# One decoder layer on eight cores: the first tile of x loaded ahead of the branch, a bank of its own for the state product, the gate's sums gathered, the gap projections in three parts of a step, and other token ranges

## The edit

Five things. (1) Ahead of the branch, the ScalarE queue loads the first prefix tile of x (a new input `x0`, 16 blocks, float32, 4 MB) and the GpSimd queue loads the first weight block. The sum of squares of this tile is now formed column-wise by TensorE with a matrix of ones, from squares that ScalarE and VectorE make, and the 16 blocks are scaled by VectorE (10) and GpSimd (6); its token-major rows are no longer read. Eight weight blocks are asked for at once, ahead of this work. Core 0, which has no prefix, loads `x0` too (zeros) and waits for it before its norm. (2) In the SSD stage the state product of a chunk is written to bank 7 and no longer to the bank of the C-state product, and waits for the previous state addition in place of VectorE's read of that bank. (3) The squares for the gate's norm keep 12 buffers, and the four matmuls that sum them run together at the step's start, one or two steps later, in alternating banks. (4) A step's fills are dealt in three parts: one among the transposes, four among the decay products, the rest among the chunks (in the last group, 1 and 2 and the rest), and the z fills are spread evenly, so that the last group keeps more of them. (5) The token ranges: core 7 goes from 808 to 776 own columns with 7416 in place of 7384 before them; cores 0 to 6 go from 1296, 1200, 1125, 1053, 976, 912, 856 to 1260, 1200, 1152, 1071, 1000, 912, 848. The orders of ScalarE, VectorE and GpSimd follow these.

```diff
...
-SHAPES = ((108, 4, 3), (100, 4, 3), (125, 3, 3), (117, 3, 3), (122, 4, 2), (114, 4, 2), (107, 4, 2), (101, 4, 2))
+SHAPES = ((105, 4, 3), (100, 4, 3), (128, 3, 3), (119, 3, 3), (125, 4, 2), (114, 4, 2), (106, 4, 2), (97, 4, 2))
...
+        self.x0 = ar.at(ar.top + 8192 + 12 * 4096, [128, 16, 512], F32)[0]
+        w0 = ar.at(ar.top + 8192, [128, 16, 128], BF16)[0]
         s_cst_sp, s_cst_po = sem("consts_sp"), sem("consts_pool")
         cst, cst32 = dram["cst"], dram["cst32"]
...
             nc.sync.dma_start(out=dst, in_=src).then_inc(s_cst_sp, 16)
         for dst, c0 in ((self.ident, 0), (self.Tm, 128), (self.Um, 256), (self.ones, 384), (self.RmT, 512), (self.bdo, 640)):
             nc.gpsimd.dma_start(out=dst[:, :], in_=cst[:, c0:c0 + 128]).then_inc(s_cst_po, 16)
+        nc.gpsimd.dma_start(out=w0[:, :, :], in_=dram["w_xbc"][0, :, :, :]).then_inc(sem("w_prefix0"), 16)
+        for j in range(4):
+            nc.scalar.dma_start(out=self.x0[:, 4 * j:4 * j + 4, :], in_=dram["x0"][:, 4 * j:4 * j + 4, :]).then_inc(sem(f"xin_loaded{j}"), 16)
 
...
         ac.wait_ge(g_xg, q - 1)
         ac.h.activation(out=xf[q % 2][:, 0:n], in_=xin[q % 4][:, 0:n], func=AF.Copy, scale=vec[:, V_GA + k:V_GA + k + 1]).then_inc(a_xf, 1)
+
+    x0 = cst.x0
+    PK = (1, 4, 7, 10, 13, 15)
+    N0 = (PW + [0])[0] + 3
+
+    def act_square0():
+        for k in range(0, 16, 2):
+            ac.wait_ge(s_xin[k // 4], 16)
+            ac.h.activation(out=xg[1][:, k, 0:N0], in_=x0[:, k, 0:N0], func=AF.Square).then_inc(a_ss, 1)
+
+    def dve_square0():
+        for k in range(1, 16, 2):
+            ve.wait_ge(s_xin[k // 4], 16)
+            ve.h.tensor_tensor(out=xg[1][:, k, 0:N0], in0=x0[:, k, 0:N0], in1=x0[:, k, 0:N0], op=ALU.mult).then_inc(v_dgr, 1)
+
+    def pe_sum0():
+        for k in range(16):
+            if k % 2:
+                pe.wait_ge(v_dgr, k // 2 + 1)
+            else:
+                pe.wait_ge(a_ss, k // 2 + 1)
+            i_ = pe.h.matmul(out=pr_ms[:, 0:N0], lhsT=ones[:, :], rhs=xg[1][:, k, 0:N0], start=k == 0, stop=k == 15)
+        i_.then_inc(p_nb, 1)
+
+    def act_root0():
+        ac.wait_ge(p_nb, 1)
+        ac.h.activation(out=rbc[:, 0:N0], in_=pr_ms[:, 0:N0], func=AF.Ln, scale=1.0 / D, bias=EPS).then_inc(a_rl, 1)
+        ac.wait_ge(a_rl, 1)
+        ac.h.activation(out=pr_st[:, 0:N0], in_=rbc[:, 0:N0], func=AF.Exp, scale=-0.5).then_inc(a_rs, 1)
+        ac.h.activation(out=rbc[:, 0:N0], in_=rbc[:, 0:N0], func=AF.Exp, scale=-0.5).then_inc(a_rbc, 1)
+
+    xb0 = [xin[0], xin[1], xin[2], xin[3], xf[0], xf[1]]
+
+    def act_gain0():
+        for j, k in enumerate(PK):
+            ac.h.activation(out=xb0[j][:, 0:N0], in_=x0[:, k, 0:N0], func=AF.Copy, scale=vec[:, V_GA + k:V_GA + k + 1]).then_inc(
+                a_xf, 1 if j < 5 else 11)
+
+    def dve_xg0():
+        ve.wait_ge(a_rs, 1)
+        for k in range(16):
+            if k not in PK:
+                ve.h.scalar_tensor_tensor(out=xg[0][:, k, 0:N0], in0=x0[:, k, 0:N0], scalar=vec[:, V_GA + k:V_GA + k + 1],
+                                          in1=pr_st[:, 0:N0], op0=ALU.mult, op1=ALU.mult).then_inc(g_xg, 1)
+
+    def pool_xg0():
+        po.wait_ge(a_rbc, 1)
+        for j, k in enumerate(PK):
+            po.wait_ge(a_xf, j + 1 if j < 5 else 16)
+            po.h.tensor_tensor(out=xg[0][:, k, 0:N0], in0=xb0[j][:, 0:N0], in1=rbc[:, 0:N0], op=ALU.mult).then_inc(g_xg, 1)
 
     def pool_xg(ti, k):
         q, n = 16 * ti + k, PW[ti] + 3
...
     def pool_prefix():
         if not NTP:
             return
-        pool_wload(0)
         pool_wdt()
-        for k in range(16):
-            pool_xg(0, k)
-            if k > 5:
-                pool_wload(k - 5)
-        for i in range(11, 20):
+        for i in range(1, 9):
+            pool_wload(i)
+        pool_xg0()
+        for i in range(9, 12):
+            pool_wload(i)
+        po.wait_ge(g_xg, 16)
+        for i in range(12, 20):
             pool_wload(i)
         po.h.dma_start(out=wx5[:, :, :], in_=dram["w_xbc"][1, :, :, :]).then_inc(s_wx[5], 16)
...
             return
-        for si in range(4):
-            act_square(0, si)
-        act_rstd(0)
-        act_rbc(0)
-        for k in range(16):
-            act_xf(0, k)
+        act_square0()
+        act_root0()
+        act_gain0()
         for c in range(NI + 1):
             for ti in due("rbc", c):
...
 
     def sp_norm():
+        for i in range(4):
+            sy.wait_ge(s_xin[i], 16)
         for t, (c0, w) in enumerate(MT_):
...
     accM = [ar.alloc([128, TT], F32) for _ in range(6)]
     zs = [ar.alloc([128, TT], F32) for _ in range(2)]
-    gsq = [ar.alloc([128, TT], BF16) for _ in range(2)]
-    rg = ar.alloc([128, TT], F32)
+    gsq = [ar.alloc([128, TT], BF16) for _ in range(12)]
+    rg = [ar.alloc([128, TT], F32) for _ in range(2)]
     SSD_TOP = ar.top
     assert SSD_TOP <= TAIL
     b_seg = [bank(3), bank(4)]
-    b_y, b_yo = bank(5), bank(6)
+    b_y, b_yo, b_st = bank(5), bank(6), bank(7)
...
 
-    fills = {-1: [("x", 0, ji, tt) for ji in range(6) for tt in range(NT)], NST: [("z", 3, i, NT - 1) for i in range(4)]}
+    zs_all = [("z", g, i, tt) for g in range(4) for tt in range(NT) for i in range(4)]
+    zcum = [0]
+    for st in range(1, NST):
+        left = 16 * NT - 4 - zcum[-1]
+        zcum.append(zcum[-1] + (3 if st < 3 * NT else min(4 * st - zcum[-1], -(-left // (NST - st)))))
+    assert zcum[-1] == 16 * NT - 4 and all(n <= 4 * st for st, n in enumerate(zcum))
+    fills = {-1: [("x", 0, ji, tt) for ji in range(6) for tt in range(NT)], NST: zs_all[-4:]}
     for st in range(NST):
         g, tt = divmod(st, NT)
         ahead = [("x", g + 1, ji, t_) for ji in range(6) for t_ in range(NT)] if g < 3 else []
-        fills[st] = ahead[6 * tt:6 * tt + 6]
-        if st:
-            gz, tz = divmod(st - 1, NT)
-            fills[st] = fills[st] + [("z", gz, i, tz) for i in range(4)]
+        fills[st] = ahead[6 * tt:6 * tt + 6] + (zs_all[zcum[st - 1]:zcum[st]] if st else [])
+    closed = {st: range(zcum[max(st - 2, 0)] // 4, zcum[max(st - 1, 0)] // 4) for st in range(NST + 1)}
     order = [f for st in range(-1, NST + 1) for f in fills[st]]
     fidx = {f: n for n, f in enumerate(order)}
...
-    def pe_gn(f):
-        z = zidx[f]
-        pe.wait_ge(a_sq, z + 1)
-        pe.wait_ge(a_gl, z // 4)
-        pe.wait_ge(a_E, 2 * CPT * min(z // 4 + 2, NST))
-        pe.h.matmul(out=b_seg[1][:, 0:TT], lhsT=ones[:, :], rhs=gsq[z % 2][:, :], start=z % 4 == 0, stop=z % 4 == 3).then_inc(p_gn, 1)
+        ac.wait_ge(p_gn, z - 11)
+        ac.h.activation(out=gsq[z % 12][:, :], in_=ycs[:, 4 * g + i, tt * TT:(tt + 1) * TT], func=AF.Square).then_inc(a_sq, 1)
+
+    def pe_gn(q, st):
+        for z in range(4 * q, 4 * q + 4):
+            pe.wait_ge(a_sq, z + 1)
+            pe.wait_ge(a_gl, q - 1)
+            pe.wait_ge(a_E, 2 * CPT * min(st, NST))
+            pe.h.matmul(out=b_seg[q % 2][:, 0:TT], lhsT=ones[:, :], rhs=gsq[z % 12][:, :], start=z % 4 == 0, stop=z % 4 == 3).then_inc(p_gn, 1)
 
     def act_gnorm(q):
         ac.wait_ge(p_gn, 4 * (q + 1))
-        ac.wait_ge(v_gt, 4 * q)
-        ac.h.activation(out=rg[:, :], in_=b_seg[1][:, 0:TT], func=AF.Ln, scale=1.0 / 512, bias=EPS).then_inc(a_gl, 1)
+        ac.wait_ge(v_gt, 4 * (q - 1))
+        ac.h.activation(out=rg[q % 2][:, :], in_=b_seg[q % 2][:, 0:TT], func=AF.Ln, scale=1.0 / 512, bias=EPS).then_inc(a_gl, 1)
         ac.wait_ge(a_gl, q + 1)
-        ac.h.activation(out=rg[:, :], in_=rg[:, :], func=AF.Exp, scale=-0.5).then_inc(a_rg, 1)
+        ac.h.activation(out=rg[q % 2][:, :], in_=rg[q % 2][:, :], func=AF.Exp, scale=-0.5).then_inc(a_rg, 1)
 
     def dve_gate(q):
...
+        pe.wait_ge(v_sadd, sst_upto(st))
         for c in range(CPT):
             i_ = pe.h.transpose(out=b_tr[T % 2][0:L, c * 128:(c + 1) * 128], in_=src[:, tt * TT + c * L:tt * TT + (c + 1) * L],
...
             pe.wait_ge(a_E, 2 * K + hf - 1)
-            if st >= 2:
-                pe.wait_ge(a_gl, st - 1)
+            pe.wait_ge(a_gl, zcum[max(st - 1, 0)] // 4)
             pe.h.matmul(out=b_seg[hf][0:L, 0:4 * L], lhsT=Um[0:L, 0:L],
                         rhs=Rb[K % 2][0:L, hf * 4:(hf + 1) * 4, :].rearrange("p h l -> p (h l)"), start=True, stop=True).then_inc(p_sg, 1)
...
         pe.wait_ge(g_xw, M + 1)
-        pe.wait_ge(v_t1, K + 1)
-        pe.h.matmul(out=b_yo[:, :], lhsT=Btk[st % 2][0:L, c, :], rhs=Xw[M % 2][0:L, :], start=True, stop=True).then_inc(p_sst, 1)
+        pe.wait_ge(v_sadd, M)
+        pe.h.matmul(out=b_st[:, :], lhsT=Btk[st % 2][0:L, c, :], rhs=Xw[M % 2][0:L, :], start=True, stop=True).then_inc(p_sst, 1)
 
     def dve_y(st, c):
         g, tt = divmod(st, NT)
@@ -1348,18 +1421,19 @@
         M, g = sidx(st, c), st // NT
         ve.wait_ge(p_sst, M + 1)
         ve.wait_ge(g_sd, M + 1)
-        ve.h.tensor_tensor(out=S[:, g * 512:(g + 1) * 512], in0=S[:, g * 512:(g + 1) * 512], in1=b_yo[:, :], op=ALU.add).then_inc(v_sadd, 1)
```

(183 more changed lines are left out.)

99 lines of the change are left out of this document (48 added, 51 removed).

## The computation

```python
a_in = _rmsnorm(h, attn_norm_g[i])
proj = a_in @ w_in[i]
z, xbc, dt_raw, q, k, v = jnp.split(proj, [o1, o2, o3, o4, o5], axis=-1)
xbc = jax.nn.silu(_causal_dwconv(xbc, conv_w[i], conv_b[i]))      # four taps
xs, bm, cm = jnp.split(xbc, [...], axis=-1)
dt = jax.nn.softplus(dt_raw + dt_bias[i])
y = _ssd(xs_h, dt, a_neg, bm, cm)                                 # chunked scan, state carried on
y = y + d_skip[i][:, None] * xs_h
y = y.reshape(b, s, SSM_INNER) * jax.nn.silu(z)
y_ssm = _rmsnorm(y in 4 groups of 512, ssm_norm_g[i])             # grouped norm after the gate
y_att = _swa_sinks(qh, kh, vh, sinks[i])                          # window 128, RoPE, sinks
h = h + jnp.concatenate([y_ssm, y_att], axis=-1) @ w_out[i]
u = _causal_dwconv(_rmsnorm(h, ffn_norm_g[i]) @ w_up[i], ffn_conv_w[i], ffn_conv_b[i])
h = h + (jax.nn.silu(g_ff) * u_ff) @ w_down[i]
gate = jax.nn.sigmoid(_rmsnorm(h, ple_norm_g[i]) @ w_ple_gate[i])
h = h + gate * _rmsnorm(p[i] @ w_ple_proj[i], ple_post_g[i])
```

## Where the time went without the edit

| | |
|---|---|
| measured time | 3214.89 us |
| profiled execution | 3215.84 us; span of its slowest core (core 7) 3214.8 us |
| spans of cores 0 to 7 | 3143.8, 3151.9, 3051.0, 3129.1, 3076.6, 3126.2, 3152.1, 3214.8 us |
| core 7, busy | PE 2868.5 us (89%), VectorE 1721.8 (54%), ScalarE 1426.5 (44%), GpSimd 839.0 (26%) |
| core 7, matmuls of an own tile's width | L2176 x2816, L2218 x1408, L1071 x1280, L2094 x1024, L1765 x640 |
| core 7, prefix projections (L412) | x4800, 495 or 499 columns, 1069.9 us busy |
| core 7, 80 to 120 us | PE busy 29.07 of 40 us, DMA share 1.03, 207 GB/s |
| core 7, one SSD step, 1573 to 1628 us | PE busy 44.23 of 55 us, granted clock 0.84 |

### Its profile

How to read it: one execution, slowest core, us unless ns; L and a number is a source line. 1 busy time by engine, 2 the same in 40 slices (tenths; PEclk the granted TensorE clock), 3 DMA queues, 4 the chain that set the end, 5 groups by cost and what they waited for, 6 DMA issues and landing times.

```text
span 3214.8 us, 49629 instructions; the slowest of 8 cores (3051.0 to 3214.8 us)
## 1 busy us (share of the span) xinstructions
PE 2868.5 (89%) x15966; PEld 1500.4 (47%) x15966; DVE 1721.8 (54%) x2649; ACT 1426.5 (44%) x2305; POOL 839.0 (26%) x881
## 2 busy tenths in 40 slices
PE   0799999999999999868876877779899999999989
PEld 0344555555555554534443433335455555555545
DVE  0476777777777776655665554411243443434245
ACT  2576666666666676444442354420131221303331
POOL 3232222222222224043334033310022221212113
PEclk9899999999999999978886988779999999999999
DMA  7843333333333343223112332136556555555436
GB/s 159 180 146 104 104 104 104 103 104 106 110 109 108 112 143 110 40 40 53 34 33 40 62 51 35 25 72 133 105 91 108 85 103 86 99 93 94 72 58 152
DMA packets 96601, 295.10 MB, mean 92 GB/s; under 512 B 12064, under 2 KB 52128, under 8 KB 85312
## 3 DMA queue, kind: packets, MB, share of 16 engines
q0 software_dynamic: 38864, 137.60, 25.1%
q1 hardware_dynamic: 57456, 154.04, 15.1%
HBM read 422.62 MB, written 6.55 MB: 134 GB/s over the span
## 4 chain that ended last, share of the span: by engine, by line
PE 80%; DVE 7%; issue 5%; ACT 4%; DMA 3%; POOL 1%; DVEq 0%; SPq 0%; ACTq 0%; POOLq 0%; PEldq 0%; PEld 0%
PE psum L412 30%; PE psum L2176 15%; PE psum L1071 7%; PE psum L2218 6%; PE psum L2094 5%; PE psum L1765 3%; PE psum L2380 2%; PE psum L453 2%; PE psum L480 2%; DVE arena L2149 1%; DMA arena<-w_down 1%; DMA arena<-x_tok 1%; DMA arena<-xT 1%; DVE arena L1091 1%; ACT arena L1848 1%
## 5 line engine op out<-in xcount | busy, mean ns | idle before, releaser
L412 PE MATMUL psum<-arena 128*128 128x495 bf16 (+1 forms) x4800 | 1069.9, 376 | 0.0
L429 DVE SCALAR_TENSOR_TENSOR arena<-psum,arena 128x492 f32<-128x492 f32 (+1 forms) x900 | 655.6, 728 | 213.6 <-ACT arena L421 142.5
L412 PEld LDWEIGHTS psum<-arena 128*128 128x128 bf16 x4800 | 461.8, 98 | 496.9 <-issue 16.3
L337 POOL TENSOR_TENSOR arena<-arena 128x495 bf16<-128x495 f32 (+1 forms) x240 | 291.6, 1237 | 853.7 <-ACT arena L329 853.6
L2176 PE MATMUL psum<-arena 128*128 128x406 bf16 (+1 forms) x2816 | 488.2, 336 | 9.0 <-DVE arena L2149 8.9
L421 ACT ACTIVATE arena<-psum,arena 128x492 f32<-128x492 f32 (+1 forms) x300 | 227.2, 757 | 359.1 <-PE psum L412 358.8
L2176 PEld LDWEIGHTS psum<-arena 128*128 128x128 bf16 x2816 | 276.5, 98 | 220.1 <-issue 15.7
L2194 DVE SCALAR_TENSOR_TENSOR arena<-psum,arena 128x404 f32<-128x404 f32 (+1 forms) x352 | 224.2, 637 | 259.2 <-ACT arena L2185 240.4
L2185 ACT ACTIVATE arena<-psum,arena 128x404 f32<-128x404 f32 (+1 forms) x176 | 120.9, 687 | 509.8 <-PE psum L2176 509.8
L1071 PE MATMUL psum<-arena 128*128 128x407 bf16 (+1 forms) x1280 | 270.2, 373 | 4.6 <-DVE arena L1091 4.6
L2218 PE MATMUL psum<-arena 128*128 128x402 bf16 (+1 forms) x1408 | 250.3, 335 | 7.1 <-DMA arena<-w_down 6.7
(11 more groups left out here) (204 smaller groups left out, 2918.4 us busy)
## 6 DMA issues: line engine op xcount, KB each, us to landing
arena<-x_tok SPq DMA_DIRECT2D x68, 1024.0 KB, 7.0
arena<-xT SPq DMA_DIRECT2D x224, 247.5 KB, 3.1
arena<-w_up POOLq DMA_DIRECT2D x88, 512.0 KB, 7.0
arena<-w_down POOLq DMA_DIRECT2D x64, 352.0 KB, 5.1
arena<-w_xbc POOLq DMA_DIRECT2D x39, 512.0 KB, 10.0
arena<-w_out POOLq DMA_DIRECT2D x16, 1024.0 KB, 9.1
arena<-w_z POOLq DMA_DIRECT2D x16, 512.0 KB, 5.2
arena<-w_q POOLq DMA_DIRECT2D x16, 512.0 KB, 5.4
```

Source lines behind the costliest of these rows:

```text
L337: po.h.tensor_tensor(out=xg[ti % 2][:, k, 0:n], in0=xf[q % 2][:, 0:n], in1=rbc[:, 0:n], op=ALU.mult).then_inc(g_xg, 1)
L412: i_ = pe.h.matmul(out=pr_pj[c % 4][:, 0:PW[ti] + 3], lhsT=Wp[:, s, k, :], rhs=xg[ti % 2][:, k, 0:PW[ti] + 3], start=k == 0, stop=k == 15)
L429: ve.h.scalar_tensor_tensor(out=acc[c % 3][:, 0:n], in0=pr_pj[c % 4][:, 2 - j:2 - j + n], scalar=cw[:, b, 2 - j:3 - j], in1=acc[c % 3][:, ...
```

## Measured

The edit saved 3.6% of the run time.

The changed kernel takes 3100.62 us (median) against 3214.39 us for the kernel before: ratio 0.9638, 95% interval 0.9607 to 0.9668.

What follows compares the result with a forecast made beforehand. The prediction took TensorE to bound core 7 nearly everywhere and core 7 to set the end. From 3215 us it took 48 for the ranges, 28 for the start and 38 for the SSD stage: 3101 us, range 3060 to 3140.

Steps and rivals of the forecast that it cites:

- three terms: On core 7: 48 us from narrower token ranges, 28 us from an earlier start, 38 us from the SSD stage.
- The ranges: Core 7's matmuls: 16 fewer columns on 7680 save 52 us, a longer prefix costs 4 us, net 48 us.
- The price of a column: Core 7's matmuls: time follows columns, at 0.425 ns a column.
- The start: Core 7's first projection moves from 85 to near 50 us; the weight stream then binds, so 28 of 35 us count.
- The SSD stage: Core 7's waits at gate's sums and state product's bank, 7 us a step, 55 us in all; 38 us counted.
- the clock: SSD stage on core 7: the clock of 0.84 should rise where gaps close; no size given.
- The end: Last core to finish: core 6 at 3078 us, core 3 about 3085 us, core 7 still last, barely.

## Review

### Why the forecast of 3101 us was right, and which of its reasons were not

The measured 3100.62 us meets the forecast, since three terms summed nearly to the fall of the core that had been last: 114 us were forecast for core 7, and its span fell by 118.3 us. Errors cancelled in that sum. The rearranged SSD stage (the state product's own bank, the gathered sums of the gate and the newly dealt fills) gave some 46 us in place of 38, the token ranges 42.5 us net in place of 48, and the first tile 29.7 us in place of 28. That the median lies within a microsecond of 3101 is luck. Each part was also run alone: the first tile took 0.9%, the SSD part 1.6% and the token ranges 1.4% off the kernel (ratios 0.9909, 0.9843, 0.9864). Their sum is 3.8%, and together they gave 3.6%. So the cause of the faster time is all three, nearly independent, with the rearranged SSD stage the largest: with it alone the kernel was 50.5 us faster, against 29 us for the first tile (0.91%) and 44 us for the ranges, after which core 3 and no longer core 7 ended last in two of three executions.

The ranges. The forecast took 16 fewer columns on 7680 matmuls of core 7 at 0.425 ns a column, 52 us, less 4 us for a longer prefix. Of this 8.7 us lie in the projections that fill the SSD stage and 43.5 us behind it. Behind it core 7's time fell by 39.1 us; the time from the first prefix projection to the SSD steps rose by 4.0 us. Net that is 42.5 us with the 7.4 us in the stage itself, so the step held and was 5.5 us too large. The price of a column was right: a block of 704 feed-forward matmuls went from 120.57 to 115.88 us, the 4.7 us that 16 columns make.

The start. The forecast said that the first projection would move from 85 to about 50 us and that the weight stream would keep 7 of the 35 us. The size was right, 29.7 us, and the reason was not. The stream took nothing back: with the first tile's change alone the first projection came 34.2 us earlier and the whole span of core 7 was 36.1 us shorter. What fell short was the start itself. Loading x ahead of the branch did not bring the first wait down much (43.5 to 37.1 us), because the branch's own first instruction on ScalarE, the activation table load, came at 34.4 us and no longer at 19.5 us; x itself had landed by 23 us. In the five kernels with this start the first projection came 19.7 to 21.1 us behind that table load, which started at 28.8 to 34.4 us, so what delays the one delays the other. The gain is in the second wait, for the scaled blocks of x, 37.9 to 10.1 us, for which ten blocks go through VectorE and six through GpSimd with nothing left to load.

The SSD stage. The forecast priced it by idle time: 7 us a step at the gate's sums and at the shared bank, 55 us in all (the whole stage of the kernel before shows 47 us, 26.0 and 21.0), of which 38 us would stay. The stage fell by 53.5 us on core 7. The narrower fills explain 7.4 us of that (1088 matmuls, 16 columns, 0.425 ns), so some 46 us are the rearrangement, and run alone it took 50.2 us off the stage: the term was too small. It was also made up differently. Both waits did vanish (26.0 us at the gate's sums became 1.9 us, and VectorE no longer holds up the state product), but TensorE now waits 43.3 us at the C-state product, where it had waited 8.1 us. Of these 16.4 us (3.6 before) are for the copy of the state, the next link of the state's chain, and 26.9 us (4.5 before) are for VectorE's masks of the products of B and C, once a step, which is another dependence. With the state product put back into the shared bank these two were 5.7 and 24.3 us. So the own bank moved some 11 us of waiting along the chain. The wait for the masks was also there with the fills dealt as before (29.0 us); what brought it, the gathered sums or the parts together, stays open. Net idle time fell by only 15.3 us. The rest, some 31 us, came from the clock: mean granted 0.81 before, 0.90 after, so that the same number of matmuls was busy for 283.3 and not 321.5 us, 7.4 us of it by narrower fills. The forecast named the clock, and gave it no number. The kernel with the SSD part alone, where no column differs, shows it cleanly on core 7: idle time 20.0 us less, busy time 30.2 us less. The shares differ by core. On core 5, whose own columns did not change, the stage went from 454.1 to 403.3 us, 26.8 us of it idle time and 24.0 us busy time; on core 1, also with unchanged columns, from 637.4 to 542.0 us, and there idle time carried two thirds (65.6 us).

The PE timeline of core 7 in a step before the change (start us, us, what; in brackets the idle time before it) shows how:

```profile
1597.19 0.88 PE L1311 MATMUL psum<-arena 101*101 101x64 bf16 x8 [2.50 <-POOL arena L1269]
1597.88 0.65 PE L1323 MATMUL psum<-arena 128*101 128x512 bf16 x1
1599.91 0.59 PE L1331 MATMUL psum<-arena 101*128 101x512 bf16 x1 [1.38 <-DVE arena L1338]
1600.29 4.69 PE L1071 MATMUL psum<-arena 128*128 128x407 bf16 x16
...
1605.41 2.94 PE L1071 MATMUL psum<-arena 128*128 128x407 bf16 x16
```

The same stretch by windows (us, then busy time of each engine, the granted clock third from the end):

```profile
1590.00:1597.00 7.00, 4.69 (x28) 2.50 (x25) 6.13 (x14) 3.69 (x7) 1.75 (x3) 1.00 0.45 75
1597.00:1600.29 3.29, 1.72 (x11) 1.07 (x12) 1.76 (x4) 0.38 (x1) 3.29 (x4) 0.50 0.93 157
1600.29:1604.98 4.69, 4.69 (x21) 2.34 (x20) 1.02 (x2) 0.63 (x1) 2.57 (x3) 0.62 0.03 7
1605.41:1608.35 2.94, 2.94 (x18) 1.67 (x17) 2.33 (x4) 0.83 (x2) 0.00 (x0) 1.00 0.00 0
```

The projection right behind gaps of 2.50 and 1.38 us takes 4.69 us, the next one of the same size, with no gap before it, 2.94 us. The granted clock is 0.50 behind the first gap, the lower of the clock's two levels, 1.2 and 2.4 GHz; it is 0.62 on average over the slow projection, which so ran in large part at that level, and 1.00 over the next. The Trainium skill, "TensorE: Matmul & The Clock Gate", section "HAM oscillation — how this bites in real kernels", describes idle gaps that bring the clock down for the work behind them; this trace agrees in that, with 0.50 behind the gap of 2.50 us. The sum of the gaps in a stage is no measure of it, though: 91.5 us of gaps went with 0.90, 93.0 us with 0.84 when the fills were dealt as before, and 104.8 us with 0.87 when the bank was shared.

Which part of the rearrangement did it. With the state product back in the shared bank, core 7's stage was 16.3 us longer (27.6 us on core 5, 46.6 on core 1, 31.5 on core 3), 13.3 us of them idle time. With the fills dealt as before it was 13.8 us longer, 12.3 us of them busy time at a clock of 0.84 in place of 0.90. So on core 7 the own bank removes idle time, and the dealt fills keep the clock up. About 16 us of the rearrangement's 46 remain for the gathered gate sums. That is a remainder and no measurement: no kernel was run with the sums alone put back, and the parts may overlap. The three shares cannot be ranked either. Two pairs of kernels whose stage on core 7 has the same code and columns differ by up to 3.3 us in its length (374.8 and 371.5 us) and 4.8 us in its busy time (321.5 and 316.7 us).

The end. The forecast had core 3 at 3085 us and core 7 last "barely". Core 3 came to between 3082.8 and 3103.9 us and shared the end with core 7. What was not seen ahead is a wait of 15.0 us of core 3 for the first K weights: its two more tokens a chunk let its attention buffers grow past the bound under which these weights are loaded early. With 118 in place of 119 tokens a chunk the wait vanished, core 3 took 3052.7 us, and core 7 ended last at 3087.3 us. The whole kernel was then hardly faster (ratio 0.9626 against 0.9638, intervals overlapping), since core 7 had been within 15 us of core 3 in every execution.

### What to carry to other kernels

When work is dealt anew into the gaps of a stage, price the clock as well as the gaps: take the stage's busy time and its mean granted clock, and ask what the same matmuls would be busy for if the clock rose. Here 321.5 us at 0.81 would be 289 us at 0.90, an estimate, and the rearrangement alone measured 291.3 us; for a smaller step it overshot (283.3 us at 0.90 would be 293 us at 0.87, and the shared bank measured 286.3 us). Expect a removed wait to come back in part at the next link of a serial chain or elsewhere: against the shared bank, the own bank took 38 us off the state product's waits (46.5 to 8.5 us), 11 us of waiting came back at the copy of the state (5.7 to 16.4 us) and 8 us at the chunk's y product, whose bank VectorE then frees late (1.1 to 8.9 us), and the stage's idle time fell by 13.3 us. In a kernel split over cores by hand, look up every layout bound that a new range may cross, core by core; 512 bytes were worth 15 us on the core that then shared the end.

### What the runs showed of the hardware that was not expected

With transfers issued ahead of the branch, the code behind it began later. The first instruction of ScalarE behind it came at 34.4 us on core 7 (19.5 us before), at 26.8 us on core 3 (13.4) and at 22.0 us on core 0 (9.3). On core 7 it came at 28.8 to 34.4 us in the five kernels with these transfers, and at 20.7 and 18.7 us in the two without them (the SSD part alone, the ranges alone). In the first 20 us the DMA engines of core 7 were busy to 0.90 (0.35 before) with 4 MB of x and the first weight block.

What the engines waited for is not settled. On core 0 the trace puts ScalarE's wait down to the constants. On core 7 it can't be these alone: they had landed by 24 us (the last was asked for at 7.2 us, and none took over 16.6 us), and VectorE's first instruction, a memset that waits for no transfer, also came at 26.6 us in place of 19.7 us. Between 25 and 34 us little moved on core 7 (a DMA share of 0.07, 0.10 MB, of which 0.07 MB are in one of the two queues that the trace marks as instruction queues). A late fetch of the instructions behind the branch would fit, but no run singles it out.

The start still gained: the first projection of core 7 came 29.7 to 36.7 us earlier in these five kernels, though ScalarE began its part of the branch 9.4 to 14.9 us later.
